# Convolution one token tile later, its weights after the first segments, and two banks swapped at each head

**Trace summary.** The page is one execution under the profiler, slowest core; times in us unless marked ns, Lnnn a source line. Parts: engine busy times, 40 slices in busy tenths (PEclk is TensorE's granted clock), DMA queues, the critical chain, the costliest instruction groups (busy, mean ns, idle before and its releaser), DMA issues.

```text
span 4066.6 us, 58220 instructions; the slowest of 8 cores (4045.7 to 4066.6 us)
## 1 busy us (share of the span) xinstructions
PE 3827.0 (94%) x19170; PEld 1785.4 (44%) x19170; DVE 1588.6 (39%) x2439; ACT 1542.4 (38%) x1976; POOL 463.5 (11%) x453
## 2 busy tenths in 40 slices
PE   4689999999999899999999999988998999999998
PEld 1344444444444444444444444444444444444443
DVE  2364533332323355542212145546666112121555
ACT  0256677788777677721111100023332111111000
POOL 2000000000000012210000012224333000000111
PEclk8899999999999999999999999999999999999999
DMA  9445354444353465643333256642223333222664
GB/s 138 105 111 123 97 114 115 118 116 118 99 123 93 136 188 178 173 112 78 75 82 78 81 144 185 179 109 78 72 71 92 86 81 81 63 59 86 185 191 139
DMA packets 309936, 462.95 MB, mean 114 GB/s; under 512 B 27058, under 2 KB 177394, under 8 KB 307700
## 3 DMA queue, kind: packets, MB, share of 16 engines
q1 hardware_dynamic: 284956, 392.90, 32.2%
q0 software_dynamic: 24688, 66.32, 10.3%
HBM read 377.17 MB, written 148.64 MB: 129 GB/s over the span
## 4 chain that ended last, share of the span: by engine, by line
PE 81%; DVE 7%; issue 4%; DMA 3%; SPq 2%; POOL 2%; ACT 2%; DVEq 0%; POOLq 0%; ACTq 0%
PE bpair L205 80%; POOL arena L646 1%; DVE arena L671 1%; SPq L458 1%; DVE arena L642 1%; PE bpair L708 1%; DVE arena L643 1%; SPq L444 1%; ACT arena L1108 1%; DMA arena<-KT_s 1%; DVE arena L838 1%; DMA arena<-mixT_s 1%; DMA arena<-w_in 1%; DVE arena L688 0%; DVE arena L841 0%
## 5 line engine op out<-in xcount | busy, mean ns | idle before, releaser
L205 PE MATMUL bpair<-arena 128*128 128x512 bf16 (+4 forms) x18402 | 3790.2, 367 | 172.0 <-DVE arena L443 40.9
L205 PEld LDWEIGHTS bpair<-arena 128*128 128x128 bf16 (+1 forms) x18402 | 1740.3, 98 | 2180.3 <-issue 276.9
L887 ACT ACTIVATE arena<-bpair 128x1024 bf16<-128x1024 f32 (+3 forms) x1152 | 1051.4, 954 | 456.4 <-PE bpair L205 448.3
L946 DVE TENSOR_TENSOR arena<-bpair,arena 128x512 bf16<-128x512 f32 x352 | 243.3, 692 | 945.3 <-PE bpair L205 945.0
L945 ACT ACTIVATE arena<-bpair 128x512 bf16<-128x512 f32 x352 | 210.5, 598 | 983.0 <-PE bpair L205 968.3
L646 POOL TENSOR_TENSOR arena<-arena 128x1 f32<-128x1 f32 x160 | 196.2, 1226 | 1266.3 <-DVE arena L645 1266.3
L671 DVE SCALAR_TENSOR_TENSOR arena<-arena,bpair 128x512 f32<-128x512 f32 x256 | 174.8, 685 | 392.8 <-PE bpair L205 388.6
L712 ACT COPY arena<-bpair 128x1024 bf16<-128x1024 bf16 x96 | 97.2, 1013 | 377.6 <-PE bpair L708 377.4
L841 DVE RECIPROCAL arena<-arena 64x128 f32<-64x128 f32 x256 | 221.6, 912 | 6.1
L688 DVE SCALAR_TENSOR_TENSOR arena<-arena 128x1024 f32<-128x1024 f32 x128 | 164.4, 1284 | 64.1 <-POOL arena L646 63.3
L684 DVE SCALAR_TENSOR_TENSOR arena<-arena 128x1024 f32<-128x1024 f32 x128 | 163.3, 1276 | 0.8 <-issue 0.8
(11 more groups left out here) (63 smaller groups left out, 574.7 us busy)
## 6 DMA issues: line engine op xcount, KB each, us to landing
arena<-V_s SPq DMA_DIRECT2D x288, 256.0 KB, 4.5
x_s<-arena SPq DMA_DIRECT2D x96, 512.0 KB, 3.0
arena<-x_s SPq DMA_DIRECT2D x96, 512.0 KB, 4.4
aT_s<-arena SPq DMA_DIRECT2D x172, 256.0 KB, 3.0
arena<-KT_s SPq DMA_DIRECT2D x288, 140.0 KB
arena<-aT_s SPq DMA_DIRECT2D x32, 1152.0 KB, 6.8
arena<-ffn_w POOLq DMA_DIRECT2D x44, 512.0 KB, 5.9
V_s<-arena SPq DMA_DIRECT2D x32, 512.0 KB, 6.7
```

The costliest lines, as they stand in the source:

```text
L205: return lambda e: e.matmul(out, lhsT=lhsT, rhs=rhs, start=start, stop=stop, skip_group_check=True)
L887: S.add('act', lambda e: e.activation(out=pT[idx % 3].b3(2, 512)[:, :, c0:512], in_=bp[:, :].rearrange("p (u t) -> p u t", u=2)[:, :, c0:5 ...
L946: S.add('dve', lambda e: e.tensor_tensor(out=at.b[:, hf * 512:(hf + 1) * 512], in0=bu, in1=sgt.b, op=ALU.mult), reads=[buk, sgt.k()], writ ...
```

**Old kernel.**

| what | before |
|---|---|
| time, median of 3 | 4069.31 us (lowest 4068.68) |
| the profiled execution: time, span of its slowest core | 4068.18 us, 4066.6 us |
| busy TensorE, VectorE, ScalarE, GpSimd | 3827.0, 1588.6, 1542.4, 463.5 us |
| busy TensorE in 40 slices of 102 us, in tenths | 4689999999999899999999999988998999999998 |
| its granted clock, in tenths of full speed | 8899999999999999999999999999999999999999 |
| busy DMA engines, in tenths | 9445354444353465643333256642223333222664 |
| one exp of a step on ScalarE (line 887), mean | 954 ns |

**Task.**

```python
proj = x @ w_in
q, k, v, f_logit, b_gate, c_gate, h = jnp.split(proj, cuts, axis=-1)
log_f = jax.nn.log_sigmoid((f_logit + b_f).astype(jnp.float32))
...
s = einsum('bhqd,bhkd->bhqk', q_blk, kh) * scale + c_blk[..., :, None] - c[..., None, :]
p = softmax(where(causal, s, -inf))
...
z = c_gate * h
y = b_gate * causal_depthwise_conv3(z, conv_w)
...
mixer = concatenate([attn, y], axis=-1) @ w_out
...
x = layer_norm(ALPHA * x + mixer(x)); x = layer_norm(ALPHA * x + swiglu(x))
```

**Change tried.** The convolution of tile t becomes the filler of the phase after the one that it filled (tiles 4 to 7 excepted), and the halo projection goes with it. Its eight weight tiles are loaded on GpSimd's queue once the third K and V segment have landed, and those first segments are loaded as soon as tile 0's gates are stored. K has eight staging buffers instead of four. PV and filler swap banks 6 and 7 at each head: at a head's first PV step no filler is issued, at its last one only what completes an open group, and deferred work is not drained ahead of it. The two halves of the layer norm statistics are separate pieces, and the last transpose before layer 1 is made within its first token tile. Also the gates of tiles 1 and up are computed within the projection.

```diff
-        kst = [A.t(256, 'kst') for _ in range(4)]
+        kst = [A.t(256, 'kst') for _ in range(8)]
...
-        def w_load(tl, src, dk):
+        def w_load(tl, src, dk, after=()):
...
+        grp = {'open': False}
...
+                grp['open'] = k0 + CH < KC
...
                 gates_b(0)
+                for n in range(AHEAD):
+                    load_seg(n)
+            if t == 2:
+                gates_a(1)
             yield from f_group(t, 1)
             if t >= 2:
                 yield from f_group(t, 0)
             gates_load(t)
+            if t == 2:
+                yield 1
+                gates_b(1)
             yield from k_groups(t, 1)
             yield from v_groups(t, 1)
             if t + 1 < 8:
                 xth_load(t + 1)
             if t >= 2:
+                gates_a(t)
                 yield from k_groups(t, 0)
+                yield 1
+                gates_b(t)
                 yield from v_groups(t, 0)
...
-                return [lambda: sc.update(stats(z.f, z.k())), lambda: self.gain(g, z, sc['mv']), lambda: self.bias(g, z, sc['rs'])]
+                return [lambda: sc.update(stats(z.f, z.k(), 1)), lambda: stats(z.f, z.k(), 2, sc), lambda: self.gain(g, z, sc['mv']), lambda: self.bias(g, z, sc['rs'])]
...
-        for k in range(8):
-            w_load(Wbch[k], w_in0[k * 128:(k + 1) * 128, 1544:3080], ('wb', k % 4))
         run(proj(0))
         xo_load(2)
         run(proj(1))
...
             if ph == 0:
-                return chain(halo(), conv(0, (0, 1), gates(1)), proj(2), conv(0, (2, 3), {2: lambda: gates_a(2), 3: lambda: gates_b(2)})), 96 + 176 + 8 + 4
-            if ph <= 4:
-                return chain(proj(ph + 2), conv(ph, hooks=gates(ph + 2))), 176 + 96 + 2
+                return proj(2), 176 + 2
+            if ph == 1:
+                return chain(proj(3), halo(), conv(0)), 176 + 96 + 9
+            if ph <= 3:
+                return chain(proj(ph + 2), conv(ph - 1)), 176 + 96 + 1
+            if ph == 4:
+                return chain(proj(6), conv(3), conv(4)), 176 + 192 + 1
             if ph == 5:
-                return chain(proj(7), conv(5, hooks=gates(7)), out_weights(), conv(6), conv(7)), 176 + 288 + 2
+                return chain(proj(7), conv(5), out_weights(), conv(6), conv(7)), 176 + 288 + 1
...
-        for n in range(AHEAD):
-            load_seg(n)
-        xo_load(3, [kseg[AHEAD - 1].k(), vseg[AHEAD - 1].k()])
+        landed = [kseg[AHEAD - 1].k(), vseg[AHEAD - 1].k()]
+        xo_load(3, landed)
+        for k in range(8):
+            w_load(Wbch[k], w_in0[k * 128:(k + 1) * 128, 1544:3080], ('wb', k % 4), landed)
...
-            bo, bok = banks[6], ('ps', 6)
+            tix = qt * 8 + h
+            bo, bok = banks[6 + tix % 2], ('ps', 6 + tix % 2)
...
+        def at_edge(k, first):
+
+            if not 0 <= k < NS:
+                return False
+            n, qt, h, u, i = steps[k]
+            return (u == 0 and i == 0) if first else (u == qt and i == 3)
...
+                k = idx - LA
                 logits(idx)
                 bal += rate
-                while bal > 0 and not done:
-                    r = next(fil, None)
-                    if r is None:
-                        done = True
-                    else:
-                        bal -= r
-                if idx >= LA:
-                    pv(idx - LA)
-                drain(2 if len(deferred) > 6 else 1)
+                if at_edge(k, True):
+                    rot['set'] = [7 - (steps[k][2] % 2)]
+                else:
+                    ending = at_edge(k, False)
+                    while not done and (grp['open'] if ending else bal > 0):
+                        r = next(fil, None)
+                        if r is None:
+                            done = True
+                        else:
+                            bal -= r
+                if k >= 0:
+                    pv(k)
+                if not at_edge(k + 1, False) or len(deferred) > 10:
+                    drain(2 if len(deferred) > 6 else 1)
                 idx += 1
...
-        ln2.flush()
+        ln2.store()
...
+                if ln2.pend and b == 2:
+                    ln2.transpose()
                 sc = stats(v.f, v.k())
```

More of the change, by code:

```diff
@@ L382, in ld @@
             S.add(eng, lambda e: e.dma_start(out=dst, in_=src), reads=extra, writes=[tile_key], dkey=dk)
-        def w_load(tl, src, dk):
+        def w_load(tl, src, dk, after=()):
             n = src.shape[1]
-            S.add('pool', lambda e: e.dma_start(out=tl.b[:, 0:n], in_=src), writes=[tl.k()], dkey=dk)
+            S.add('pool', lambda e: e.dma_start(out=tl.b[:, 0:n], in_=src), reads=list(after), writes=[tl.k()], dkey=dk)
         def xo_keys(t):
@@ L424, in build, with load_seg @@
               reads=[onesrow.k()], writes=[('KTo',)], dkey='c15')
+        segs = [(qt, h, u) for qt in range(8) for h in range(H) for u in range(qt + 1)]
+        def load_seg(n):
+            qt, h, u = segs[n]
+            sl = n % NSEG
+            S.add('sp', lambda e: e.dma_start(out=kseg[sl].b[0:70, :], in_=KT_s[h, :, u * 1024:(u + 1) * 1024]),
+                  reads=[('KTd', u, 0, h // 2), ('KTd', u, 1, h // 2), ('KTc', u), ('KTo',)], writes=[kseg[sl].k()], dkey=('sgK', sl))
+            S.add('sp', lambda e: e.dma_start(out=vseg[sl].b, in_=V_s[h, u].rearrange("p b c -> p (b c)")),
+                  reads=[('Vd', u, ab, i) for ab in range(2) for i in range(2)], writes=[vseg[sl].k()], dkey=('sgV', sl))
         cnt = {'k': 0, 'v': 0, 'f': 0}
@@ L436, in group @@
                 S.add('pe', [mm(bk[0:rows, :], lhs(kc), rhs(kc), kc == 0, kc == 7) for kc in range(k0, k0 + CH)], reads=reads, writes=[bkk])
+                grp['open'] = k0 + CH < KC
             return bk, bkk
         def k_evict(t, ab, hp, bk, bkk):
-            ks = kst[cnt['k'] % 4]
+            ks = kst[cnt['k'] % 8]
             cnt['k'] += 1
@@ L634, in conv, with stats @@
                 xo_load(t + 4)
-        def stats(z, zk):
-            sc = lnscr[ln_ctr[0] % 8]
-            ln_ctr[0] += 1
+        def stats(z, zk, step=0, sc=None):
+            if step < 2:
+                sc = lnscr[ln_ctr[0] % 8]
+                ln_ctr[0] += 1
             stt, mv, ve, rs = sc['st'], sc['mv'], sc['ve'], sc['rs']
-            S.add('dve', [lambda e: e.bn_stats(out=stt.f[:, 0:6], in_=z[:, 0:512]),
-                          lambda e: e.bn_stats(out=stt.f[:, 6:12], in_=z[:, 512:1024])], reads=[zk], writes=[stt.k()])
-            S.add('dve', lambda e: e.bn_aggr(out=mv.f[:, 0:2], in_=stt.f[:, 0:12]), reads=[stt.k()], writes=[mv.k()])
+            if step < 2:
+                S.add('dve', lambda e: e.bn_stats(out=stt.f[:, 0:6], in_=z[:, 0:512]), reads=[zk], writes=[stt.k(0)])
+            if step == 1:
+                return sc
+            S.add('dve', lambda e: e.bn_stats(out=stt.f[:, 6:12], in_=z[:, 512:1024]), reads=[zk], writes=[stt.k(1)])
+            S.add('dve', lambda e: e.bn_aggr(out=mv.f[:, 0:2], in_=stt.f[:, 0:12]), reads=[stt.k(0), stt.k(1)], writes=[mv.k()])
             S.add('dve', lambda e: e.tensor_scalar(out=ve.f[:, 0:1], in0=mv.f[:, 1:2], scalar1=EPS, scalar2=None, op0=ALU.add), reads=[mv.k()], writes=[ve.k()])
@@ L760, in out_block @@
             p = ln1.pieces(g)
-            for fn in p[:2] + [lambda: (p[2](), ln1.store())]:
+            for fn in p[:3] + [lambda: (p[3](), ln1.store())]:
                 deferred.append((('ln', g % 3), fn))
@@ L770, in w1_load @@
             S.add('pool', lambda e: e.dma_start(out=w.b3(8, 256), in_=ffn_w1[L, j]), writes=[w.k()], dkey=('W1', j % 3))
[L773 to L781, removed]
         def chain(*gens):
@@ L798, in build @@
         run(proj(1))
-        def gates(t):
-            return {0: lambda: gates_a(t), 1: lambda: gates_b(t)}
         def fill_of(ph):
             if ph == 0:
-                return chain(halo(), conv(0, (0, 1), gates(1)), proj(2), conv(0, (2, 3), {2: lambda: gates_a(2), 3: lambda: gates_b(2)})), 96 + 176 + 8 + 4
-            if ph <= 4:
-                return chain(proj(ph + 2), conv(ph, hooks=gates(ph + 2))), 176 + 96 + 2
+                return proj(2), 176 + 2
[5 more added lines that the diff above has]
+                return chain(proj(6), conv(3), conv(4)), 176 + 192 + 1
             if ph == 5:
-                return chain(proj(7), conv(5, hooks=gates(7)), out_weights(), conv(6), conv(7)), 176 + 288 + 2
+                return chain(proj(7), conv(5), out_weights(), conv(6), conv(7)), 176 + 288 + 1
             def last():
```

**Predicted.** TensorE was taken to bound nearly the whole kernel, with gains only where it idles: 35 + 8 + 20 + 6 - 18 - 4 = 47 us less, 4022 us, range 3985 to 4058 us.

**Outcome.** Run time stayed within half a per cent, down by 0.45%.

The changed kernel takes 4053.8 us (median of 7 runs; the four that count in the ratio took 4046.95 to 4053.8 us) where the kernel before takes 4069.15 us: a ratio of 0.9955, with a 95% interval of 0.9939 to 0.9971, some 18 us less. Runs in which the cores of a die were granted a lower clock are left out of every ratio here. The time lies in the stated range, but 18 us were gained where 47 were forecast.

The account below looks back on a forecast made before the run.

Parts of the forecast that it names:

- The start: Up to about 163 us, TensorE's waits for K evictions and the first K segment shrink: 35 us gained, 23 us from later weights.
- The weights beside the first segments: Convolution weights now loaded after the first segments, beside segment loads: a cost of perhaps 4 us.
- Two banks at each head: Between 300 and 2100 us TensorE waits 26.3 us for the copy out of the one PV bank; about 20 us go.
- Late input tiles: Tile four later is loaded only after tile 0 to 2's convolution ends its phase: three stalls of about 6 us, 18 us lost.
- The first attention phase: Convolution leaves a stretch where VectorE was crowded, while its TensorE work only moves: 8 us gained.
- The late transpose: At the join of the layers TensorE waits 6.9 us for the last normalization before the second layer: 6 us gained.
- strongest way to the other side: Heads without filler at both edges wait for exp, stalls double, start only 15 us shorter: about 4085 us; no separate chance given.
- the three stalls: Waits of the next phases for input tiles loaded late, after tile 0 to 2's convolution: about 6 us each, 18 us.

**Why the prediction was wrong: a gain at the start that the same transfers largely took back, and a bank that only changed its wait.**

The kernel became 18 us faster (ratio 0.9955), not 47. Two terms of the forecast's sum failed, by about 20 us each. The swap of the two banks, forecast to gain 20 us, gained nothing: without it TensorE idles 96.1 us in attention, with it 96.2. And the late convolution weights, forecast to cost 4 us beside the first segments, were the main part of 23 us: TensorE's wait for K segments in attention rose from 0.4 to 23.8 us. With the weights alone put back to the start this wait was 6.9 us and attention 14.5 us shorter, but the first exp came at 143.6 us and not at 122.2, and the ratio was 0.9957, as good as unchanged.

- **The start, forecast 35 us: right.** The first exp came 40.4 us earlier (122.2 against 162.6, medians over the cores). The weights' part was taken as 23 us, from their share of the cast traffic, and the run that put them back shows 21.4. The other 19.0 us came with the other edits, among them the earlier segment loads and the eight K buffers.

- **The weights beside the first segments, forecast 4 us: wrong, 23.4 us of waits for K segments, 16.9 of them by the weights.** The forecast named no wait behind this cost. What it left out is SyncE's queue: there the fourth segment stands behind six stores of K and V, and is issued after them. From 129 to 157 us the cast loads held 94.3% of the DMA engines' time and SyncE's queue 2.4%, and one K store alone was held 21.47 us at its issue. The six stores took 36.0 us to issue where they had taken 10.8, and TensorE waited 23.9 us at once for the fourth segment (slowest core). With the weights loaded one at a time, eight steps apart, the longest wait fell to 7.8 us, the first query tile from 73.1 to 56.1 us, and the ratio was 0.9937 (0.9907 to 0.9968, which overlaps the changed kernel's interval). The forecast could have read this cost from the trace before the change: while the cast loads of the start filled the engines, one V store was held 24.13 us at its issue. The forecast said that stores queue behind cast loads there, and did not carry it over to the place to which it moved 3 MB of them. The Trainium skill says on its page "DMA: Bandwidth & Descriptors", section "Issuing engines are not separate DMA queues", that transfers run on the same 16 engines and interleave, whichever engine started them. The trace agrees in that both shares, 94.3% and 2.4%, are of the same 16 engines; how unequal they are is the trace's alone.

- **Two banks at each head, forecast 20 us: wrong, about nothing.** The waits for the copy of the PV bank did fall, from 33.2 to 0.5 us. But with the swap undone, and with it the steps without filler at the edges of heads, TensorE idled 96.1 us in attention, with both 96.2, and the ratios are 0.9954 and 0.9955. The step that failed was to count a wait that goes as time that is gained. PV now takes the bank that a filler group left one step before, and waits for that group's eviction: PV pairs without filler wait 17.1 us after the change and 19.7 before. With the filler closed one step earlier these fell to 6.1 us and attention became 5.6 us shorter (1577.4 against 1583.0). A theory that the filler's catching up in bursts was behind it fell: with no group begun behind another in one step the ratio stayed at 0.9953.

- **Late input tiles, forecast 18 us: right in kind, too large.** The next phase does wait for the own-token tile, three times as forecast, but 3.7, 1.1 and 2.0 us, 6.7 in all (means over the cores); the loads land in 9.4 to 10.3 us, and more of that is hidden than the 5 us that were allowed.

- **The first attention phase, forecast 8 us: near, though the 8 us were worked out from no row.** Without the wait for K segments, TensorE's idle time in the first two query tiles fell from 24.8 to 13.1 us. With the swap of banks undone it was 15.4, so most of the fall does not hang on the swap; no run shows how much of it the convolution's leaving brought.

- **The late transpose, forecast 6 us: near.** From the last exp to the first gelu of the second layer TensorE's idle time fell from 17.8 to 11.3 us (means over the cores), and 3.1 us of lead go again after it. The late transpose and the split statistics were not tried apart.

- **The lower clock, not in the forecast: 5.7 us.** More of attention's matmuls ran at half speed, so attention's busy time grew.

The forecast also gave a strongest way to the other side: heads without filler at their edges wait 1 us for exp 64 times, the three stalls double, and the start gains 20 us less. From its own terms that is 4022 + 64 + 18 + 20 = 4124 us, not the 4085 that it states. It did not come: TensorE's waits for exp in attention are 6.3 us in all.

By place, the lead of 40.4 us at the first exp loses 26.5 in attention (20.8 of idle time, the rest busy time), gains 8.5 from the last exp to the first gelu and loses 3.1 behind it, which leaves 19.3 us at the end of the profiled executions.

What stays open: how the 19 us of the start divide between the other edits; why 6.9 us of waits for K segments stay with the weights at the start; and where some 9 us of the waits that the swap brought lie. The waits other than for the copy are 95.7 us with the swap and 69.4 without it, and the PV pairs are 17.1 us of these 26.3.

**What to carry to other kernels.**

Before a transfer is put off, read what the queues issue at its new place, and follow the queue behind it: here a segment load was held by stores ahead of it that found the engines full. And when a second buffer takes a wait away, ask who had that buffer last and how long ago; here the swap's new waits fell from 17.1 to 6.1 us once the new bank had been free for a step more.

**What was not expected of the hardware.**

The K stores on SyncE's queue after the change, 0 to 330 us, core 1 (ns, shortest/median/longest to issue, then first and last start):

```profile
L457 SPq DMA_DIRECT2D KT_s<-arena x29: 497/560/21473, 30.3 to 328.6; - x29
```

A store's issue, mostly 0.5 to 0.6 us long, was held 21.47 us while cast loads filled the engines, and the hardware queue then got 2.4% of the engines' time against 94.3% of the software queue's (129 to 157 us after the change). The Trainium skill, page "DMA: Bandwidth & Descriptors", section "Queues, rings and completion order", has each engine take turns between its queues, a packet at a time. The packets that the profile counts in that stretch, 1295 against 211, do not look like equal turns; whether they are the packets of that section, and why the stores got so few, is not shown by any run here.
